# Two accumulators for alternate expert blocks, added on GpSimd, and four gather buffers in place of two

## What was changed

Results of even blocks (and of the shared expert) are added into a first array, those of odd blocks into a second, which is zeroed in an early stage. A scatter waits for the scatter of the block two before it. ScalarE waits for that landing itself, in place of a count that GpSimd passed on. Gathers go into four buffers, one pair further ahead; TensorE's loop over pairs is unrolled by two for that. In the closing stage both arrays are loaded, and GpSimd adds them ahead of VectorE's work. The final norm's weights are loaded there too, and no longer during the expert stage. Left out of the diff: one hunk that declares semaphores.

```diff
@@ -169,14 +169,14 @@
         x1_d = nc.dram_tensor("x1_d", [T, D], F32, kind="Internal").ap()
         tok_d = nc.dram_tensor("tok_d", [E * CAP + 1, 2 * B_], F32, kind="Internal").ap()
         mod_d = nc.dram_tensor("mod_d", [1 + TS, 4, D], F32, kind="Internal").ap()
-        acc_d = nc.dram_tensor("acc_d", [TPAD, D], F32, kind="Internal").ap()
+        acc_d = [nc.dram_tensor(f"acc_d{i}", [TPAD, D], F32, kind="Internal").ap() for i in range(2)]
 
 
         ident = sb("ident", [P, P])
         ones = sb("ones", [P, P])
         eps = sb("eps", [P, 1])
         g = Shared()
-        g.row = sb("row", [1, 2 * P + 2], I32)
+        g.row = sb("row", [1, 2 * P + 3], I32)
         g.idx = sb("idx", [P, NBLK], U32)
         g.wsl = sb("wsl", [P, NBLK])
         g.nc, g.a, g.o, g.sem, g.maker, g.acc, g.side = nc, a, o, sem, maker, acc, side
@@ -548,7 +548,7 @@
 
         zero = sb("zero", [P, D // 2])
         zero_ready, pad_zero = sem("zero_ready"), sem("pad_zero")
-        blank = [g.h2_d[T:TPAD], g.acc_d[T:TPAD]]
+        blank = [g.h2_d[T:TPAD], g.acc_d[0][T:TPAD], g.acc_d[1]]
         fill = sb("fill", [P, B_, 2])
         fill_ready, fill_out = sem("fill_ready"), sem("fill_out")
         ROWS = range(0, E * CAP + 1, P)
@@ -1108,14 +1108,14 @@
         xe0 = [dense.tile(f"xes{x}", HX + KD * T + (2 + j) * D, [KD, B_], F32R) for j, x in enumerate("hl")]
         sg = [dense.tile(f"sg{i}", HX + NT * D + i * FE, [FE]) for i in range(2)]
         hh = [dense.tile(f"hh{i}", HX + KD * T + NT * D + i * FE, [FE]) for i in range(2)]
-        xg = [dense.tile(f"xg{i}", 2 * T + i * D, [D]) for i in range(2)]
+        xg = dense.tile("xg", 0, [4, D])
         raw = [late.tile(f"raw{i}", BX + i * 2 * KD * FE, [2, KD, FE]) for i in range(2)]
         rawd = [late.tile(f"rawd{i}", BX + 8 * D + i * 2 * D, [2, D]) for i in range(2)]
         xe = [[late.tile(f"xe{i}{x}", BX + 12 * D + (2 * i + j) * D, [KD, B_], F32R) for j, x in enumerate("hl")] for i in range(2)]
         hT = [[late.tile(f"hTe{i}{x}", BX + 16 * D + (2 * i + j) * FE, [2, B_], F32R) for j, x in enumerate("hl")] for i in range(2)]
         wd = [late.tile("wdh", WS, [2, 2, D], F32R), dense.tile("wdl", 4 * T, [2, 2, D], F32R)]
         ys = [late.tile(f"ys{i}", WS + 4 * D + i * D, [D]) for i in range(2)]
-        g.fw, g.g2p = dense.tile("fw", 0, [D]), dense.tile("g2p", T, [D])
+        g.g2p = late.tile("g2p", WS + 6 * D, [D])
 
         def two(name):
             return [sem(f"{name}{i}") for i in range(2)]
...
@@ -1307,24 +1307,20 @@
             shared_rows(3)
             keep_h2(NT)
             group(1)
-            sp.wait_ge(root, NTT)
-            sp.dma_start(g.fw, a["final_norm_w"].rearrange("(o d) -> o d", o=1).to_broadcast([P, D])).then_inc(tail_in, 16)
-            sp.wait_ge(x1_out[0], 16 * (NT // 2 + 1))
-            sp.wait_ge(h2_ready, NTT)
-            sp.dma_start(g.g2p, g.mod_d[0:1, 3, :].to_broadcast([P, D])).then_inc(tail_in, 16)
             group(2)
             for b in range(4, NTT):
                 shared_rows(b)
             for i in range(3, NGRP):
+                if i == 4:
+                    sp.wait_ge(wsl_done, 1)
+                    sp.dma_start(g.g2p, g.mod_d[0:1, 3, :].to_broadcast([P, D])).then_inc(tail_in, 16)
                 group(i)
             for i in range(2):
                 sp.wait_ge(x1_out[i], 16 * (5 - i))
-            sp.wait_ge(tail_in, 32)
+            sp.wait_ge(tail_in, 16)
 
         @blk.gpsimd
         def _(pool):
-            pool.sem_inc(y_free[0], 6)
-            pool.sem_inc(y_free[1], 5)
             pool.wait_ge(lready, 1)
             pool.dma_start(o["conv_p"].rearrange("l b w d -> (l b w) d"), lrow[0:2, :]).then_inc(lout, 16)
             pool.dma_start(o["conv_s"].rearrange("l b w d -> (l b w) d"), lrow[2:18, :]).then_inc(lout, 16)
@@ -1358,40 +1354,39 @@
                                         in_offset=bass.IndirectOffsetOnAxis(ap=rowidx[0:n, c:c + 1], axis=0)).then_inc(trow_in, 16)
 
             def gather(u, c):
-                pool.wait_ge(x_mm[u], c + 1)
                 b = 2 * c + u
-                pool.indirect_dma_start(out=xg[u], out_offset=None, in_=g.h2_d,
+                if b >= NSH + 4:
+                    pool.wait_ge(x_mm[u], c)
+                pool.indirect_dma_start(out=xg[:, b % 4, :], out_offset=None, in_=g.h2_d,
                                         in_offset=bass.IndirectOffsetOnAxis(ap=g.idx[:, b:b + 1], axis=0),
-                                        bounds_check=T, oob_is_err=False).then_inc(x_in[u], 16)
+                                        bounds_check=T, oob_is_err=False).then_inc(x_in[b % 4], 16)
 
             def scatter(u, c):
                 pool.wait_ge(ys_ready[u], c + 2)
-                if 2 * c + u > NSH:
-                    pool.wait_ge(y_out[1 - u], 16 * (c - 4))
-                    pool.sem_inc(y_free[1 - u], 1)
+                if c > 5 - u:
+                    pool.wait_ge(y_out[u], 16 * (c - 5 + u))
                 b = 2 * c + u
-                pool.indirect_dma_start(out=g.acc_d, out_offset=bass.IndirectOffsetOnAxis(ap=g.idx[:, b:b + 1], axis=0),
+                pool.indirect_dma_start(out=g.acc_d[u], out_offset=bass.IndirectOffsetOnAxis(ap=g.idx[:, b:b + 1], axis=0),
                                         in_=ys[u], in_offset=None, compute_op=ALU.add).then_inc(y_out[u], 16)
 
             pool.wait_ge(idx_done, 1)
             gather(1, 4)
-            for u in range(2):
-                gather(u, 5)
-            for u in range(2):
-                gather(u, 6)
+            for c in (5, 6, 7):
+                for u in range(2):
+                    gather(u, c)
             pool.wait_ge(row_done, 2)
             used = pairs_in_use(pool)
             pool.wait_ge(ys_out[0], 16 * 5)
             pool.wait_ge(ys_out[1], 16 * 4)
             scatter(1, 4)
             for c in range(5, NPAIR):
-                if c + 2 < LEAST:
+                if c + 3 < LEAST:
                     for u in range(2):
-                        gather(u, c + 2)
-                elif c + 2 < NPAIR:
-                    with pool.If(used > c + 2):
+                        gather(u, c + 3)
+                elif c + 3 < NPAIR:
+                    with pool.If(used > c + 3):
                         for u in range(2):
-                            gather(u, c + 2)
+                            gather(u, c + 3)
                 if c < LEAST:
                     for u in range(2):
                         scatter(u, c)
@@ -1509,13 +1504,14 @@
                 if t >= 5 and t % 2:
                     rank((t - 5) // 2)
 
-            def turn(u, c):
+            def turn(u, c, half=None):
+                k, e = half or divmod(c, 2)
                 if 2 * c + u < NSH if type(c) is int else False:
                     pe.wait_ge(xs_in[u], c * 16 + 16)
                     rows = xgs[u]
                 else:
-                    pe.wait_ge(x_in[u], c * 16 - (48 if u else 64))
-                    rows = xg[u]
+                    pe.wait_ge(x_in[e * 2 + u], k * 16 - (16 if e or u else 32))
+                    rows = xg[:, e * 2 + u, :]
                 pe.wait_ge(xlo[1 - u], c + (u + 1))
                 out = xps.rearrange("p a (b c) -> p (a b) c", b=4)
                 for k in range(KD):
@@ -1561,8 +1557,8 @@
                         mm = three(yps[:, hf, :], [x[:, f, :] for x in hT[u]], wk, f == 0, f == 1)
                 mm.then_inc(y_mm[u], 1)
 
-            def step(u, c, w, w_next):
-                turn(u, c + 1)
+            def step(u, c, w, w_next, half=None):
+                turn(u, c + 1, half)
                 gate_up_begin(1 - u, c + u, w_next)
                 turn_h(u, c)
                 gate_up_end(1 - u, c + u, w_next)
@@ -1616,11 +1612,13 @@
             step(0, 4, 0, FIRST)
             step(1, 4, FIRST, word(pe, 10))
             used = pairs_in_use(pe)
-            with pe.Fori(5, NPAIR - 1) as i:
-                with pe.If(used > i + 1):
-                    w = [word(pe, i * 2 + d) for d in range(3)]
-                    for u in range(2):
-                        step(u, i, w[u], w[u + 1])
+            with pe.Fori(0, (NPAIR - 5) // 2) as j:
+                for q in range(2):
+                    i = j * 2 + (5 + q)
+                    with pe.If(used > i + 1):
+                        w = [word(pe, i * 2 + d) for d in range(3)]
+                        for u in range(2):
+                            step(u, i, w[u], w[u + 1], (j + 3, q))
             L = used - 1
             w = [word(pe, L * 2 + d) for d in range(2)]
             gate_up_begin(1, L, w[1])
@@ -1757,12 +1755,12 @@
                     act.wait_ge(ys_out[u], c * 16)
                 A(ys[u].rearrange("p (a c) -> p a c", a=2), yps, ACT.Copy).then_inc(ys_ready[u], 1)
                 act.wait_ge(ys_ready[u], c + 2)
-                act.dma_start(g.acc_d[s:s + n, :], ys[u][0:n, :]).then_inc(ys_out[u], 16)
```

(44 more changed lines are left out.)

## What the kernel has to compute

```python
def _moe(h, ...):                       # h: (T, D) = (1088, 1024), float32
    ...                                 # top 8 of 64 experts per token, tokens sorted by expert
    def run(args):                      # blocks of 128 rows, each with one expert
        tok, e = args
        xb = hpad[tok]                  # gather
        act = jax.nn.silu(xb @ we_gate[e]) * (xb @ we_up[e])
        return act @ we_down[e]
    out = lax.map(run, (tok_buf.reshape(n_blocks, MOE_BLOCK), blk_e)).reshape(P, D)
    routed = jnp.zeros((T + 1, D), out.dtype).at[tok_buf].add(out * w_buf[:, None])[:T]   # scatter-add
    shared = (jax.nn.silu(h @ ws_gate) * (h @ ws_up)) @ ws_down
    return routed + shared
...
x = x + g2[:, None] * ffn
y = _rmsnorm(x, final_norm_w)
```

## Baseline

| | before |
|---|---|
| median of 3 runs | 2850.41 us (2830.58 to 2853.73) |
| profiled execution, its own time | 2844.84 us |
| its span | 2842.7 us |
| granted TensorE clock, mean | 0.932 |
| PE busy | 2492.1 us (88%) |
| DVE busy | 1293.4 us (46%) |
| ACT busy | 1009.5 us (36%) |
| POOL busy | 422.5 us (15%) |
| gathers `xg<-h_d,idx` | 97, mean 1393 ns on POOL |
| scatters `acc_d<-ys,idx` | 97, mean 1900 ns on POOL |
| software DMA queue | 102.10 MB |
| all DMA | 438.77 MB |

### One profiled run, no edit

How to read it: one execution, slowest core, us unless ns; L and a number is a source line. 1 busy time by engine, 2 the same in 40 slices (tenths; PEclk the granted TensorE clock), 3 DMA queues, 4 the chain that set the end, 5 groups by cost and what they waited for, 6 DMA issues and landing times. The chain is left out here.

```text
span 2842.7 us, 39660 instructions
## 1 busy us (share of the span) xinstructions
PE 2492.1 (88%) x13074; PEld 2134.2 (75%) x13075; DVE 1293.4 (46%) x1669; ACT 1009.5 (36%) x1135; POOL 422.5 (15%) x326
## 2 busy tenths in 40 slices
PE   8829989989989986999999879998899989899970
PEld 3319879879879875999998668777777767788760
DVE  1222233234233233112245865665667776556634
ACT  1223012013013012222133415565666665555632
POOL 0010000000000000000000552233333223232320
PEclk9969989999999997999999989999999999999985
DMA  7433134133023014224233445988899998888946
GB/s 270 150 62 67 16 62 70 21 61 77 15 63 76 15 48 120 45 44 100 45 109 139 140 166 190 295 282 255 267 299 311 333 329 258 279 248 238 289 113 207
DMA packets 194263, 438.77 MB, mean 154 GB/s; under 512 B 17450, under 2 KB 122155, under 8 KB 177466
## 3 DMA queue, kind: packets, MB, share of 16 engines
q1 hardware_dynamic: 157338, 326.43, 36.8%
q0 software_dynamic: 34368, 102.10, 14.9%
q10 hardware_dynamic: 2464, 8.91, 0.8%
HBM read 367.43 MB, written 85.16 MB: 159 GB/s over the span
## 5 line engine op out<-in xcount | busy, mean ns | idle before, releaser
L2076 DVE TENSOR_TENSOR wgul<-raw,wguh 128x1536 fp32r<-128x1536 f32 (+1 forms) x192 | 295.9, 1577 | 34.6 <-ACT wguh L1732 31.6
L1373 POOL DMA_INDIRECT acc_d<-ys,idx x97 | 184.3, 1900 | 634.7 <-DMA acc_d<-ys,idx 420.4
L1732 ACT ACTIVATE wguh<-raw 128x1536 fp32r<-128x1536 f32 (+1 forms) x192 | 244.1, 1339 | 22.6 <-DMA raw<-we_up 19.0
L1527 PE MATMUL side<-wguh,xe1l 128*128 (+1 forms) x424 | 182.3, 430 | 13.1 <-issue 13.1
L689 PE MATMUL acc<-h_hi,wi0hi 128*128 128x384 f32 (+1 forms) x480 | 175.4, 365 | 0.0
L1527 PE MATMUL side<-wguh,xe0l 128*128 (+1 forms) x416 | 173.9, 418 | 0.6 <-DVE wgul L2076 0.6
L1528 PE MATMUL side<-wgul,xe1h 128*128 (+1 forms) x424 | 171.4, 404 | 0.0
L1529 PE MATMUL side<-wguh,xe1h 128*128 (+1 forms) x424 | 171.1, 404 | 0.0
L689 PE MATMUL acc<-h_lo,wi0hi 128*128 128x384 f32 (+1 forms) x480 | 166.2, 346 | 0.0
L689 PE MATMUL acc<-h_hi,wi0lo 128*128 128x384 f32 (+1 forms) x480 | 166.0, 346 | 0.0
L1529 PE MATMUL side<-wguh,xe0h 128*128 (+1 forms) x416 | 165.4, 398 | 0.0
(11 more groups left out here) (396 smaller groups left out, 5694.4 us busy)
## 6 DMA issues: line engine op xcount, KB each, us to landing
raw<-we_gate SPq DMA_DIRECT2D x64, 1024.0 KB, 9.1
raw<-we_up SPq DMA_DIRECT2D x64, 1024.0 KB, 12.4
rawd<-we_down SPq DMA_DIRECT2D x64, 1024.0 KB, 7.1
win<-w_in SPq DMA_DIRECT2D x50, 512.0 KB, 9.1
slab<-w_ada SPq DMA_DIRECT2D x16, 1536.0 KB, 7.1
wr<-w_in SPq DMA_DIRECT2D x16, 512.0 KB, 8.2
yc_d<-hT POOLq DMA_DIRECT2D x4, 1088.0 KB, 5.5
og_d<-ogT POOLq DMA_DIRECT2D x4, 1088.0 KB
```

What stands on the lines that cost most here:

```text
L1373: pool.indirect_dma_start(out=g.acc_d, out_offset=bass.IndirectOffsetOnAxis(ap=g.idx[:, b:b + 1], axis=0), in_=ys[u], in_offset=None, comp ...
L1527: M(out, x[1], w[0], start=first, stop=False)
L1732: A(wgu[0][:, 1 - p, :, lo:hi, :], src[:, :, lo:hi, :], ACT.Copy).then_inc(gu_hi, 1)
L2076: V.tensor_tensor(wgu[1][:, 1 - p, :, lo:hi, :], src[:, :, lo:hi, :], wgu[0][:, 1 - p, :, lo:hi, :].bitcast(F32), ALU.subtract).then_inc(g ...
```

## Measured

New time over old: 0.9855, so faster.

The changed kernel took 2804.15 us (median of 4 runs, 2803.28 to 2804.65) against 2850.34 us for the kernel before (4 runs, 2830.58 to 2853.73): a ratio over all runs of 0.9855, interval 0.9816 to 0.9894 (the two medians alone are 46.2 us, 1.6%, apart). It is about 1.5% faster. The profiled execution took 2803.78 us, its span is 2802.2 us.

A forecast was written before the change was run, and what follows sets the result against it. The prediction saw no single engine limiting the expert stage throughout, with scatters and gathers waiting in GpSimd's queue. From 2850 us it took 50 us off the expert stage and added 18 us for the closing stage: 2818 us, range 2788 to 2845.

The forecast's parts named there:

- Both waits should nearly vanish: Expert stage: TensorE's 64.4 us wait for gathered rows and ScalarE's 62.1 us wait for a free output buffer nearly go.
- The stage was put at 50 us less: Expert stage: 64 us of waits and some of the lost clock, less what moves to the DMA engines.
- the lost clock: Expert stage, TensorE: 490 matmuls in 2500 to 2600 us at clock 1.00, against 402 in 2200 to 2300 at 0.94.
- That stretch gains nothing: Expert stage, 2200 to 2300 us: no gain, because the DMA engines were already 0.98 busy there.
- later weights: Expert stage: gathers that no longer wait will make the weights late instead; no separate size given.
- The closing stage was put at 18 us more: Closing stage: more loads about 16 us, GpSimd's addition some 4 us, together +18 us with some of it hidden.
- One addition was put at 1 to 3 us: Closing stage ring: GpSimd's addition costs 1 to 3 us per turn of three tiles, some 4 us in all.
- some 16 us for the bytes of the loads: Closing stage: a third load of 4.5 MB in all and the final weights' 0.5 MB add about 16 us.
- The work ahead of the first scatter was put at zero: Ahead of the expert stage: clearing the second array early was put at zero.
- The rival, that the waits only turn into waits for weights: Whole expert stage limited by the DMA engines: only 15 us gained, closing stage costs 22 us, 2857 us.

## Afterwards

### Why the prediction was right, and which terms were mis-sized

**The main cause: one chain of scatters set the pace of the expert stage.** Every scatter added into one array and so waited for the landing of the one before it. A landing took a median of 9.8 us and the scatters stood 10.57 us apart, 83 of 96 within 1.5 us of the landing before, so blocks could hardly follow one another faster, whatever the engines did. With the second sum and only two gather buffers the kernel took 2802.37 us, within 2 us of the whole change (2804.15 us; before 2850.34 us, and 2844.87 us when timed again beside it). With four gather buffers and one sum it took 2851.84 us, no gain. After the change the scatters follow one another every 9.81 us (1771.2 to 2712.7 us in 96 steps) although one takes a median of 10.5 us to land, and 59 of the 96 go out before the one ahead of them has landed, which one chain forbids. ScalarE's direct wait for a landing was changed together with the second sum and not tried alone; with one sum it could give little, since the scatters already went out right behind the landings. What sets the pace now is in half of the stage TensorE itself: six of the twelve groups of eight blocks take 74.6 or 74.7 us, 9.3 us a block, and TensorE is all but fully busy there.

**"Both waits should nearly vanish" (TensorE's for gathered rows, ScalarE's for an output buffer): right, but the four gather buffers had no part in it.** The prediction saw that gathers stood in GpSimd's queue behind waits for landings, and credited the second sum and the deeper gathers together. TensorE's wait for gathered rows, 64.4 us before, was 1.0 us with the second sum alone. With the deeper gathers alone it vanished too, but came back as 67.7 us of waiting for the split of a product, behind ScalarE's wait for an output buffer (62.1 us before, 208.5 us then). The visible wait was only where the pace of the scatters surfaced.

**The stage was put at 50 us less and lost 73.2 us.** TensorE's idle time fell from 108.6 to 53.9 us, 55 us, near the wait that had been shown; the other 18 us were its busy time, 919 to 901 us for the same 4359 matmuls, at a mean granted clock of 0.98 in place of 0.95. Of the windows of 100 us from 1800 to 2600 us after the change, only those from 2100 to 2300 us, where TensorE stood idle most (7 and 11 us), show a granted clock under 1.00, the level of 2.4 GHz: 0.98 and 0.95. Before, six of these eight windows were below it, at 0.93 to 0.98. The prediction named the lost clock but let the DMA engines take back all of it and more.

**"That stretch gains nothing" because its DMA share is 0.98: right.** From 2200 to 2300 us there were 402 matmuls before and 407 after, at a share of 0.98 both times; the nine blocks that lay there before took 102.5 us, and 99.7 us after. Gathers and scatters that no longer wait for landings came with later weights, as forecast: ScalarE's wait for them rose from 19.0 to 53.8 us. With a third of the weights' bytes left out the nine blocks took 86.6 us and the stage was 24.6 us shorter. What the forecast overrated was how much of the stage this is: of the eight windows from 1800 to 2600 us five held 481 matmuls or more, in place of one.

**The closing stage was put at 18 us more and cost 23.6 us.** The second load with GpSimd's addition cost 18.2 us: with one load and no addition the stage took 58.2 us, against 76.4 us after the change and 52.8 us before. One addition was put at 1 to 3 us and took 2.35 us in the chain that ended last, about twice VectorE's 1.23 us. But the prediction counted some 4 us for all of them and some 16 us for the bytes of the loads, and the chain shows it nearly the other way round: five additions, 11.9 us, stand in it, and its waits for loads grew from 30.2 us with one load to 34.8 us. The near total hid that; the split is read from the chains and not shown by a run. Most of the remaining 5.4 us goes to loading the final weights in this stage, which the prediction had counted as bytes only: they stand ahead of the second tile's rows, and the kernel that differs from before in this stage by that load alone spent 3.8 us more there. The Trainium skill's "GPSIMD Engine Reference", section 3.1 (Elementwise — side-by-side cycle accounting), measures such an addition at 4497 ns for 2,048 columns, about twice VectorE's time; half of that would be an estimated 2.25 us for the 1,024 columns here, and the trace agrees with its 2.35 us.

**The work ahead of the first scatter was put at zero and was 9.1 us longer.** That isn't settled. The second array is zeroed at about 190 us, but the first scatter started at 1761.2, 1769.0, 1769.5 and 1771.2 us in four kernels that zero it and at 1762.1 and 1765.8 us in two that don't, so the zeroing can't be told from the spread.

**The rival, that the waits only turn into waits for weights and the time is 2857 us, fell** on its first half: they did so for some 35 us of ScalarE's time, not for the whole stage; its 22 us for the closing stage were nearer to the 23.6 us than the forecast's 18. Forecast 2818 us, measured 2804.15 us: the stage came out 23.2 us below its term, the closing stage 5.6 us and the work ahead 9.1 us above theirs, which leaves 8.5 us; the other 5.5 us are that the traced execution of before (2844.84 us) lay so far below its median. That the forecast came within 14 us is in part luck: a gain put 23 us too low and costs put 15 us too low nearly met.

**On the chain's own price.** The Trainium skill's "DMA: Bandwidth & Descriptors", section "Anatomy of one DMA — SWDGE (gpsimd) path", fits a transfer of GpSimd's at 2.0 us plus its bytes at 436 GB/s; for the 512 KB of a block that is an estimated 3.2 us, by which the one chain would have been far from full. The trace disagrees for these transfers: a scatter that adds needed 5.9 us at the least and 9.8 us in the median. The measurement decides. That two such scatters in flight could lose a sum where they name the same row is stated on the same page, in "Rules for kernel authors"; no run here shows it, and scatters without an order were not tried.

### What to carry to other kernels

Divide the time from the first to the last of a series of ordered transfers by their number, and set it beside one transfer's time to landing: where the two are near each other (10.57 and 9.8 us here) that order is probably the pace, and splitting its target in two can pay, whatever wait the busiest engine shows. Surer still is to count how many went out right behind the landing of the one before (83 of 96 here). More buffers ahead of a queue that waits on something else only moved the wait to the next engine (64.4 us to 67.7 us here). Price what joins the two targets again in the stage that does it (18 us here), with every added step that stands in the chain of its ring, and not by bytes alone.

### What the runs showed that was not expected

The spread of the times went with the chain. With one sum the kernel before took 2823.34 to 2854.09 us in 13 runs and the one with four gather buffers 2837.69 to 2869.74 us in 10; with two sums the times lie within 2803.28 to 2804.65 us and within 2801.13 to 2804.1 us (4 runs each). That fits a time which is a sum of 97 landings, each of 6 to 14 us, but no run separates it from another cause.
